# The order of the last two down-projection chunks of a feed-forward stage on TensorE

### What is the reference?

```python
def conv_ffn(h, rows, width, w_up, w_cf, b_cf, w_down):
    u, gate = jnp.split(h @ w_up, 2, axis=-1)
    u = dwconv_grid(u, w_cf, b_cf, rows, width)
    return (jax.nn.silu(u) * gate) @ w_down
...
        hx = modulate_2(rmsnorm(x, g_pre_ffn[i]), sh2, sc2)
        x = x + gt2 * rmsnorm(conv_ffn(hx, rows, GRID_W, w_up[i], w_cf[i], b_cf[i], w_down[i]), g_post_ffn[i])
```

### What was edited?

Chunks 9 and 10, the last two, no longer go onto y one after the other. The loop makes down products for chunks 0 to 8 only. After it TensorE does, in this order: chunk 9 onto token tile 0, the two `gain_row` matmuls, chunk 10 onto token tile 0, chunk 9 onto token tile 1, chunk 10 onto token tile 1. `end_of_y` is the function that the other stages use for the same order.

```diff
-            def last_rows_onto_y(m, ah, al):
-                split_ready(m)
-                for t in range(2):
-                    mm = last_tile_onto_y(m, ah, al, t)
-                mm.then_inc(s_mm, 1)
-
             def end_of_y(m, r0, r1, between, then):
...
+                def out_of(c):
+                    at_ = lambda b: (lambda k, s: b[:, c % 2, T * k + s.start:T * k + s.stop])
+                    return at_(chi), at_(clo)
+
                 def down(c):
                     pe.wait_ge(s_cact, c + 1)
-                    at_ = lambda b: (lambda k, s: b[:, c % 2, T * k + s.start:T * k + s.stop])
-                    if c < CF - 1:
-                        rows_onto_y(M_DN[c], at_(chi), at_(clo), first=c == 0)
-                    else:
-                        last_rows_onto_y(M_DN[c], at_(chi), at_(clo))
+                    rows_onto_y(M_DN[c], *out_of(c), first=c == 0)
+
+                def gains():
+
+                    pe.wait_ge(s_ue, CF - 1)
+                    pe.wait_ge(s_fa, CF - 1)
+                    gain_row(U_FF2, 0)
+                    gain_row(U_FF2, 1)
+                    pe.wait_ge(s_cact, CF)
...
@@
                         if c:
                             pe.wait_ge(s_fa, c)
                         up(M_GA[c + 1], 4 + (c + 1) % 2)
-                    else:
-
-                        pe.wait_ge(s_ue, c)
-                        pe.wait_ge(s_fa, c)
-                        gain_row(U_FF2, 0)
-                        gain_row(U_FF2, 1)
-                    down(c)
+                    if c < CF - 2:
+                        down(c)
+                pe.wait_ge(s_cact, CF - 1)
+                end_of_y(M_DN[CF - 2], out_of(CF - 2), out_of(CF - 1), gains, lambda: None)
```

### What did one profiled run look like?

One profiled execution on the slowest core, in us unless ns is written; L12 is line 12 of the kernel. 1 busy time (PEld: TensorE's weight loads), 2 busy tenths in 40 slices (PEclk: granted clock), 3 DMA queues, 4 the chain that ended last, 5 costly groups with the idle time before them and its releaser, 6 DMA issues.

```text
span 1054.2 us, 17268 instructions
## 1 busy us (share of the span) xinstructions
PE 1021.2 (97%) x7099; PEld 898.3 (85%) x7099; DVE 793.2 (75%) x1175; ACT 533.7 (51%) x696; POOL 59.7 (6%) x77
## 2 busy tenths in 40 slices
PE   6899999999999999999999999999998999999997
PEld 3587699889988999887989899899988689999995
DVE  2458698768878988866968678662589689878786
ACT  4443554334446457765544454453744565544543
POOL 0000000000000000000710000000162000000000
PEclk9999999999999999999999999999999999999999
DMA  9998689987997996003989776733333267455511
GB/s 339 384 367 329 228 319 363 316 326 280 330 328 258 278 378 272 2 19 136 390 299 318 276 279 241 243 99 118 122 121 104 97 233 247 161 200 179 182 40 40
DMA packets 130937, 243.56 MB, mean 231 GB/s; under 512 B 6488, under 2 KB 97195, under 8 KB 124715
## 3 DMA queue, kind: packets, MB, share of 16 engines
q1 hardware_dynamic: 126352, 238.77, 64.5%
q10 hardware_dynamic: 4507, 3.69, 1.3%
HBM read 239.30 MB, written 1.05 MB: 228 GB/s over the span
## 4 chain that ended last, share of the span: by engine, by line
PE 80%; DVE 10%; ACT 4%; DMA 3%; issue 2%; SPq 0%; POOL 0%; DVEq 0%; ACTq 0%; POOLq 0%
PE bank L1861 24%; PE bank L1793 11%; PE bank L1795 11%; PE bank L1794 11%; PE bank L1873 3%; DVE wlo L1092 2%; PE bank L1704 2%; PE bank L1749 2%; PE bank L1809 1%; PE bank L1808 1%; PE bank L1807 1%; DMA raw<-in_a_w_in_dram 1%; PE bank L2138 1%; PE bank L2164 1%; DMA raw<-in_ada_w_dram 1%
## 5 line engine op out<-in xcount | busy, mean ns | idle before, releaser
L1092 DVE TENSOR_TENSOR wlo<-raw,whi 128x2048 fp32r<-128x2048 f32 x145 | 330.1, 2282 | 79.0 <-ACT whi L660 77.2
L660 ACT ACTIVATE whi<-raw 128x2048 fp32r<-128x2048 f32 x145 | 275.1, 1898 | 144.3 <-PE bank L1861 79.8
L1793 PE MATMUL bank<-hcat,whi 128*128 128x256 f32 x1096 | 312.6, 285 | 0.6 <-DVE wlo L1092 0.6
L1794 PE MATMUL bank<-hcat,whi 128*128 128x256 f32 x1096 | 310.2, 283 | 0.0
L1795 PE MATMUL bank<-hcat,wlo 128*128 128x256 f32 x1096 | 310.2, 283 | 0.0
L1793 PEld LDWEIGHTS bank<-hcat,whi 128*128 128x128 f32 x1096 | 209.2, 191 | 7.2 <-issue 4.2
L1794 PEld LDWEIGHTS bank<-hcat,whi 128*128 128x128 f32 x1096 | 209.3, 191 | 1.4
L1795 PEld LDWEIGHTS bank<-hcat,wlo 128*128 128x128 f32 x1096 | 209.1, 191 | 0.0
L1662 DVE SCALAR_TENSOR_TENSOR cvt<-ut,vec,cvt 128x189 f32<-128x189 f32 (+2 forms) x176 | 68.2, 429 | 22.2 <-ACT cvt L1058 19.8
L1861 PE MATMUL bank<-whi,fhi 128*128 128x512 f32 x240 | 77.0, 402 | 0.0
L1861 PE MATMUL bank<-whi,flo 128*128 128x512 f32 x240 | 74.6, 392 | 0.0
(11 more groups left out here) (389 smaller groups left out, 1689.8 us busy)
## 6 DMA issues: line engine op xcount, KB each, us to landing
raw<-in_ada_w_dram SPq DMA_DIRECT2D x40, 1024.0 KB, 8.1
raw<-in_ff_w_in_dram SPq DMA_DIRECT2D x32, 1024.0 KB, 6.8
raw<-in_ff_w_out_dram SPq DMA_DIRECT2D x32, 1024.0 KB, 6.8
raw<-in_w_ada_dram SPq DMA_DIRECT2D x24, 1024.0 KB, 6.3
raw<-in_w_up_dram SPq DMA_DIRECT2D x22, 1024.0 KB, 5.1
raw<-in_w_in_dram SPq DMA_DIRECT2D x12, 1024.0 KB, 5.4
raw<-in_w_down_dram SPq DMA_DIRECT2D x11, 1024.0 KB, 5.9
raw<-in_ada_w_dram SPq DMA_DIRECT2D x16, 512.0 KB, 11.9
```

The lines of the kernel that those rows point to most:

```text
L660: act.activation(whi[:, m % SPL, 0:w], raw[:, pl.nm[m] % RAW, 0:w], ACT.Copy).then_inc(s_hi, 1)
L1092: dve.tensor_tensor(wlo[:, m % SPL, 0:w], raw[:, pl.nm[m] % RAW, 0:w], whi[:, m % SPL, 0:w], ALU.subtract).then_inc(s_lo, 1)
L1793: pe.matmul(dst, wh[:, kt, n], ah[:, kt, :], start=kt == 0, stop=False)
L1794: pe.matmul(dst, wh[:, kt, n], al[:, kt, :], start=False, stop=False)
```

### How fast was the old version?

| what | before |
|---|---|
| median of 3 runs | 1058.02 us |
| lowest and highest run | 1054.96 and 1058.25 us |
| the profiled execution, its own time | 1055.91 us |
| its span | 1054.2 us |
| its granted TensorE clock, mean | 0.996 |
| TensorE matmuls busy | 1021.2 us (97%) |
| VectorE busy | 793.2 us (75%) |
| ScalarE busy | 533.7 us (51%) |

### Did it help?

Change in run time: +0.37%.

| what | before | after |
|---|---|---|
| median of 20 runs | 1055.83 us | 1060.61 us |
| lowest and highest run | 1054.48 and 1060.14 us | 1057.85 and 1063.78 us |
| ratio after to before, 95% interval | | 1.0037 (1.0028 to 1.0047) |
| the profiled execution, its own time | 1055.91 us | 1060.77 us |
| its span | 1054.2 us | 1059.0 us |

The change makes the kernel slower by 0.37%, 3.9 us by the ratio (3.0 to 5.0 by its interval; 4.8 us between the medians). The time lies inside the predicted range, and only 0.9 us above the 1059.7 us predicted, but the move is about twice the 1.9 us forecast. That the time came so close is luck: the prediction started from 1058.0 us, the median of three runs, and the median of 20 runs of the same kernel is 1055.8 us.

A forecast was written before the change was run, and what follows sets the result against it. The prediction took VectorE to set the pace in the last stage, with TensorE waiting for clo of chunk 10. It added 1.9 us to 1058.0 us for 1059.9 us, and predicted 1059.7 us, between 1057 and 1062.5.

The forecast's parts named there:

- The pace is set by VectorE, and the change cannot make its input come earlier: Last stage: TensorE waits until 1040.91 us for VectorE to write clo of chunk 10; nothing in the change makes that earlier.
- 12 matmuls leave that wait and cost 2.75 us behind it: Chunk 9's matmuls onto token tile 1 move behind the wait for clo of chunk 10; tile 1 of y comes 2.75 us later.
- VectorE's slack absorbs some of it, so that 1.9 to 2.0 us are left: At the end VectorE, formerly busy with tile 0, is free when the last squares come; the end moves 1.9 to 2.0 us.
- The rival, that the store of tile 1 gains because it no longer competes with that of tile 0: Final stores: no competition between the tiles' stores, and scatter hides the rest, giving 1057.5 us, not slower; no separate chance given.
- The longer idle time costs TensorE's clock nothing in the likely case: Last stage: about 3.1 us idle instead of 0.3 adds no clock term; the opposite risk, a slower clock, was given 6%.
- A fall would cost 8 us: Opposite risk behind the last wait: 36 matmuls at half speed add some 8 us, giving 1068 us; chance 6%.

### Why the direction was right and the size was half

The kernel got slower by 0.37% (3.9 us; 4.7 us in a second set of runs) for two reasons. The first is that 12 matmuls, chunk 9's onto token tile 1, were moved from ahead of TensorE's wait for VectorE to behind it: 2.1 us at the end of the kernel. The second is that TensorE then stood idle for 3.06 us, and its granted clock fell to 0.50 for some 3.4 us of the matmuls that followed: 1.5 us. With TensorE's idle time filled by matmuls of zeros, so that only the moved matmuls were left of the change, the kernel was 2.4 us slower than before (0.7 to 4.1). With the moved matmuls left out, so that only the idle time was left, it was 2.2 us slower (0.7 to 3.7). With both taken away it took the time of before (ratio 0.9988, 0.9976 to 1.0000).

The time itself was predicted at 1059.7 us and measured at 1060.6 us, and that it is so close is luck: the sum started from 1058.0 us, 2.2 us above what the kernel before takes by 20 runs, and this made up for most of what the forecast of the move, 1.9 us, lacked. Within 0.3% had been given a chance of 0.80, and slower by more, which is what came, 0.16.

**The pace is set by VectorE, and the change cannot make its input come earlier: right.** TensorE waited for clo of the last chunk (the low part of its input, which VectorE writes) in all six profiles (two of the change, one each of the kernel before, of that with the idle time filled, of that with the idle time alone and of that with neither). In each of them clo was ready 7.7 us after TensorE had turned from that chunk's gate product to the next matmul, with the new order or the old, and in the kernel after TensorE waited for it 3.06 us instead of 0.32.

**12 matmuls leave that wait and cost 2.75 us behind it: right.** With the idle time filled, the 36 matmuls took 8.27 us from first to last start, where the 24 of before took 5.39: 2.88 us more.

**VectorE's slack absorbs some of it, so that 1.9 to 2.0 us are left: right.** In that same kernel the tail from TensorE's first matmul on the last chunk to the last update of x was 2.1 us longer than before. VectorE had been late with token tile 0 when the squares of the last bank came; afterwards it waited for them, 0.52 us in this kernel.

**The rival, that the store of tile 1 gains because it no longer competes with that of tile 0: it did not come.** Each store landed 2.6 us after its issue, before and after, and from VectorE's last pair of updates to the end of the span it was 4.5 us before and 4.4 us after: 0.1 us at most.

**The longer idle time costs TensorE's clock nothing in the likely case: wrong.** This is the step that failed: the sum had no term for the clock. I gave 6% to a fall and took the likely case without it, since the clock read 1.00 in a stretch, 5 to 10 us into the kernel, in which TensorE was busy for 2.17 of 5 us. Both profiles of the change, and that of the idle time alone, show the granted clock at 1.00 throughout the pause and at 0.50, the level of 1.2 GHz, from some 0.6 to 1.5 us after the matmuls had begun again.

The stretch that I relied on was also read wrongly. Right behind it, in the same profile of the kernel before, stand matmuls of zeros with 512 columns, and the same matmuls come again later (line, engine, operation, count, shortest/middle/longest ns, first and last start):

```profile
L1742 PE MATMUL bank<-zb x3: 634/634/634, 11.8 to 12.7; 128*128 128x512 bf16 x3
...
L1742 PE MATMUL bank<-zb x14: 379/379/379, 22.6 to 25.4; 128*128 128x512 bf16 x14
```

The early ones take 634 ns each and start 0.43 us apart, as the slow matmuls of the last stage do at 0.50 (0.63 us each, 0.43 us apart), and the later ones take 379 ns, as the zeros do in the last stage at 1.00. Yet the granted clock reads 1.00 for both. So at the start of the kernel TensorE most likely ran at its lower level, whatever the column says; the durations of the matmuls would have told.

The Trainium skill, page "TensorE: Matmul & The Clock Gate", section "What's actually happening", names the same two levels and says that "the default state is throttled, and activity releases the throttle". The trace agrees with the levels, 1.00 and 0.50, with 0.90 only in the stretches of 1 us in which the level changes; and the slow matmuls at the start of the kernel agree with the default.

**A fall would cost 8 us: wrong too.** That took all 36 matmuls at half speed. Only about 8 of them ran at the lower level, some 3.4 us in all, with starts 0.43 us apart instead of 0.23, and the 36 took 9.80 instead of 8.27 us: 1.5 us.

The same page of the Trainium skill, section "Wait — 56ns, not 53.3ns?", has 426.7 ns from start to start for 512 columns at the lower level and 215.7 ns at the higher. The trace agrees with the first (0.43 us), and shows 0.23 us for the second.

So the sum should have been 1.9 + 1.5 = 3.4 us, and the tail grew by 3.6 us in the profile of the change. The chance of 0.16 for slower by over 0.3% was too low in consequence, as it held a fall of the clock at 6% only.

The 3.6 us of the tail lie inside the interval of the timed runs (3.0 to 5.0 us). The rest up to the 4.8 us between the medians I put down to scatter, which is argued and not shown: timed runs of one and the same kernel differ by 6 us, and the clock also falls in other places, in some executions and not in others (below). The idle time alone cost 1.2 us in the one profile and 2.2 us (0.7 to 3.7) in the timed runs, which agree within the interval. Why the clock falls only after the matmuls have begun again, and how short a pause would have been harmless, stays open too.

### What carries over to other kernels?

Ask which wait ends last before you spread the work of the last stage: the 12 matmuls that stood ahead of TensorE's wait for VectorE cost nothing there, and behind it they cost 2.9 us, less the 0.8 us of slack that VectorE had. From this I conclude, though no run here shows such a case, that an order by token tiles can pay only for work that such a wait does not already hide. And price TensorE's pause apart from the work: a pause of 3 us was followed by 3.4 us of slow matmuls, which cost 1.5 us; 12 matmuls of zeros into a free bank took that part of the loss away. Where the level of the clock matters, check the column against how long matmuls of one shape take.

### What did the runs show of the hardware?

Around the pause of 3 us in the last stage the clock fell not in the pause but after it, when TensorE was busy again, and stayed low for some 3.4 us of full work. The profile of the change has a second case, in another stage, at line 2299. Its timeline and its stretches:

```profile
802.90 3.21 PE L2299 MATMUL bank<-eb 64*128 64x128 f32 x32 [3.06 <-DVE eb L1562]
```

```profile
800.00:802.00 2.00, 0.00 (x0) 0.00 (x0) 1.97 (x5) 1.43 (x2) 0.52 (x1) 1.00 0.40 164
802.00:804.00 2.00, 1.10 (x16) 0.97 (x16) 2.00 (x3) 1.99 (x3) 0.00 (x0) 0.96 0.00 0
804.00:806.00 2.00, 2.00 (x18) 1.79 (x16) 2.00 (x1) 1.32 (x1) 0.00 (x0) 0.50 0.04 8
806.00:808.00 2.00, 2.00 (x14) 1.96 (x13) 2.00 (x4) 0.65 (x1) 0.00 (x0) 0.68 0.40 53
```

The pause is of the same 3.06 us, and the clock is again low only behind it. In the six profiles together TensorE pauses for 3.05 to 3.07 us seven times, three times in the last stage and four times at this line, and the clock falls behind all seven. With shorter pauses it sometimes falls and sometimes not: behind a pause of 2.0 us at the same place, near 791 us (795 in one profile), it fell in two of six profiles, and in the profile of the change it fell inside a pause of 1.96 us that ends at 128.60 us. A long pause at the start of the kernel, 4.0 us before 6.77, tells nothing, as the clock column is in doubt there.

In the kernel before the clock also fell in a stretch in which TensorE's records leave no idle time at all, at 456 to 464 us in its stretches:

```profile
456.00:460.00 4.00, 4.00 (x28) 3.73 (x27) 3.14 (x12) 4.00 (x9) 0.00 (x0) 0.76 0.02 4
460.00:464.00 4.00, 4.00 (x16) 3.21 (x15) 0.35 (x1) 1.49 (x3) 0.00 (x0) 0.82 0.00 0
```

So a TensorE that the profile counts as busy is not always at its higher level. These falls also go with the scatter of the time. In all six profiles the code ahead of the last 21 us is the same, and the last stage's wait, which ends between 1040.51 and 1045.55 us, comes to its end later the more often the clock fell on the way: twice where it ends at 1040.51 and 1040.91, three times at 1042.18, four times at 1042.28 and 1042.30, and five times, once for twice as long, at 1045.55.
